# Ten places for expert matrices, two fixed pairs loaded ahead, and another place for the last pair's down matrices

**Profiler page.** How to read it: one execution, slowest core, us unless ns; L and a number is a source line. 1 busy time by engine, 2 the same in 40 slices (tenths; PEclk the granted TensorE clock), 3 DMA queues, 4 the chain that set the end, 5 groups by cost and what they waited for, 6 DMA issues and landing times.

```text
span 3056.7 us, 37576 instructions
## 1 busy us (share of the span) xinstructions
PE 2843.5 (93%) x15372; PEld 2046.1 (67%) x15372; DVE 1659.7 (54%) x2713; ACT 1024.3 (34%) x1640; POOL 18.7 (1%) x36
## 2 busy tenths in 40 slices
PE   7997888998888899999999999999999978899998
PEld 5875755334444478786567788886867755678887
DVE  5576755332222553439435345556899968453444
ACT  4336233110101332534424222235222265543343
POOL 0000000000000000000000000000000000000000
PEclk9998989999999999999999999999999989999999
DMA  8531004899999622220321345520222210222220
GB/s 302 185 113 56 3 3 175 363 427 428 428 428 428 253 88 78 83 83 29 110 83 49 138 169 208 195 76 28 83 89 83 92 47 28 89 105 97 97 83 28
DMA packets 138325, 453.03 MB, mean 148 GB/s; under 512 B 7232, under 2 KB 10944, under 8 KB 125760
## 3 DMA queue, kind: packets, MB, share of 16 engines
q1 hardware_dynamic: 129968, 434.38, 37.2%
q10 hardware_dynamic: 5904, 8.14, 0.8%
q0 software_dynamic: 2304, 8.39, 0.7%
HBM read 446.70 MB, written 4.19 MB: 148 GB/s over the span
## 4 chain that ended last, share of the span: by engine, by line
PE 72%; DVE 13%; DMA 10%; ACT 3%; issue 2%; SPq 0%; DVEq 0%; ACTq 0%
PE bank L476 16%; PE bank L478 16%; PE bank L477 16%; DMA A<-in_expert_w 9%; PE bank L2168 5%; PE bank L2811 3%; DVE A L3555 2%; DVE ring_parts L472 2%; PE bank L608 1%; PE bank L1544 1%; PE bank L2188 1%; PE bank L3452 1%; PE bank L490 1%; DMA ring<-in_w_in 1%; DVE small L3795 1%
## 5 line engine op out<-in xcount | busy, mean ns | idle before, releaser
L478 PE MATMUL bank<-A_parts,ring_parts 128*128 128x512 f32 (+1 forms) x992 | 388.5, 392 | 0.0
L472 DVE TENSOR_TENSOR ring_parts<-ring,A_parts 128x1024 fp32r<-128x1024 f32 x200 | 243.8, 1223 | 247.3 <-ACT A_parts L465 247.1
L465 ACT ACTIVATE A_parts<-ring 128x1024 fp32r<-128x1024 f32 x200 | 209.6, 1053 | 436.1 <-PE bank L478 418.5
L476 PE MATMUL bank<-A_parts 128*128 128x512 f32 x728 | 287.3, 395 | 3.4 <-DVE ring_parts L472 3.2
L477 PE MATMUL bank<-A_parts 128*128 128x512 f32 (+1 forms) x720 | 278.9, 387 | 0.0
L476 PE MATMUL bank<-h_parts,A_parts 128*128 128x512 f32 (+1 forms) x688 | 270.2, 393 | 2.5 <-DVE h_parts L2604 2.3
L477 PE MATMUL bank<-h_parts,A_parts 128*128 128x512 f32 x664 | 259.3, 391 | 0.0
L478 PE MATMUL bank<-h_parts,ring_parts 128*128 128x512 f32 x648 | 253.3, 391 | 0.0
L2168 PE MATMUL bank<-ring,A 128*64 128x512 f32 (+1 forms) x960 | 219.0, 594 | 34.1 <-DMA ring<-in_expert_w 21.2
L478 PEld LDWEIGHTS bank<-A_parts,ring_parts 128*128 128x128 f32 (+1 forms) x992 | 187.2, 189 | 40.2
L477 PE MATMUL bank<-ring_parts 128*128 128x512 f32 x512 | 200.5, 392 | 0.0
(11 more groups left out here) (692 smaller groups left out, 5223.4 us busy)
## 6 DMA issues: line engine op xcount, KB each, us to landing
ring<-in_expert_w SPq DMA_DIRECT2D x62, 2048.0 KB, 17.4
ring<-in_w_in SPq DMA_DIRECT2D x37, 2048.0 KB, 8.4
A<-in_expert_w SPq DMA_DIRECT2D x33, 2048.0 KB, 21.3
ring<-in_w_ada SPq DMA_DIRECT2D x24, 2048.0 KB, 12.3
ring<-in_w_ff SPq DMA_DIRECT2D x16, 2048.0 KB, 8.1
ring<-in_w_ffn_gate SPq DMA_DIRECT2D x5, 2048.0 KB, 7.8
ring<-in_w_ffn_up SPq DMA_DIRECT2D x5, 2048.0 KB, 7.7
ring<-in_w_o SPq DMA_DIRECT2D x4, 2048.0 KB, 7.8
```

The costliest lines, as they stand in the source:

```text
L465: act.activation(parts(s.shaped(high(s.q % 2))), s.raw(), ACT.Copy).then_inc(sem("split_high"), 1)
L472: eng.tensor_tensor(parts(s.raw()), s.raw(), parts(s.shaped(high(s.q % 2))), ALU.subtract)\
L476: pe.matmul(out, parts(w_high), parts(r_low), start=start, stop=False)
L478: return pe.matmul(out, parts(w_low), parts(r_high), start=False, stop=stop)
```

**Old kernel.**

| | before |
|---|---|
| time, median of 3 runs | 3059.04 us |
| the profiled execution: its own time | 3058.58 us |
| the profiled execution: span | 3056.7 us |
| TensorE matmul busy, share of the span | 2843.5 us, 93% |
| VectorE busy | 1659.7 us, 54% |
| ScalarE busy | 1024.3 us, 34% |
| mean granted TensorE clock, of full speed | 0.974 |
| chain that ended last: transfers | 10% of the span |
| of it the waits on expert matrices | 9% of the span |
| issues of expert matrices in the stage | 96 of 2048 KB |

**Reference program.**

```python
pg = jax.nn.softmax((xt @ wg + bg).astype(jnp.float32), axis=-1)
grp = jnp.argmax(pg, axis=-1)
el = (xt @ we + be).astype(jnp.float32).reshape(n, N_GROUPS, EXPERTS_PER_GROUP)
el_grp = jnp.take_along_axis(el, grp[:, None, None], axis=1)[:, 0]
top_logit, top_e = lax.top_k(el_grp, TOP_K)
gate = pg_top * jax.nn.softmax(top_logit, axis=-1)
...
def expert_block(args):
    xb, e = args
    return (jax.nn.silu(xb @ w1[e]) * (xb @ w3[e])) @ w2[e]
```

**Modification.** There are ten places instead of eight: gates and ups have two sets, one for even and one for odd pairs, and down has one set. `spare` is new, and the constants of the routing move to other tiles of A; three constant squares are dropped or folded into another and the scratch for dynamic DMA is set to 2048 bytes. Experts 0 to 3 are the first two pairs whatever the routing says, and eight of their matrices are asked for at earlier points (`scan_out`, `y_gdn`, `tile_ready`), two more around the routing. SyncE's order is now gates and ups of pair i + 2, then downs of pair i + 1. The number of pairs is rounded to an even one. The down matrices of the last pair go to the places of the even gates, after the last but one pair's gate matmuls. The heaviest-first sorting leaves out experts 0 to 3 instead of 0 and 1.

```diff
 N_UNEVEN = 4
+N_STATIC = 2
...
+        spare = sb("spare", [P, KD * 512])
...
-            for i, far in enumerate((1.0, -1.0)):
+            for i, far in enumerate((2.0, -2.0, 1.0, -1.0)):
...
-            step(dve.tensor_scalar(r_extra, r_fold, 15.0 - N_UNEVEN, CAP / 2.0, ALU.is_gt, ALU.mult))
-            step(dve.scalar_tensor_tensor(r_extra, r_fold, 15.0, r_extra, ALU.is_lt, ALU.mult))
+            step(dve.tensor_scalar(r_extra, r_fold, 16.0 - N_STATIC - N_UNEVEN, CAP / 2.0, ALU.is_gt, ALU.mult))
+            step(dve.scalar_tensor_tensor(r_extra, r_fold, 16.0 - N_STATIC, r_extra, ALU.is_lt, ALU.mult))
...
-            step(dve.tensor_scalar(n_pairs, iota[:, 0:8], 2.0, None, ALU.mult))
+            step(dve.tensor_scalar(n_pairs, iota[:, 0:8], 4.0, None, ALU.mult))
             step(dve.tensor_scalar(n_pairs, n_pairs, spill_end[:, 31:32], None, ALU.is_lt))
             step(dve.tensor_reduce(rank[:, 0:1], n_pairs, AX_X, ALU.add))
-            step(dve.tensor_scalar(pairs_i, rank[0:1, 0:1], float(N_EXP // 2), None, ALU.add))
-            step(dve.tensor_scalar(last_pair_i, rank[0:1, 0:1], float(N_EXP // 2 - 1), None, ALU.add))
+            step(dve.tensor_scalar(pairs_i, rank[0:1, 0:1], 2.0, float(N_EXP // 2), ALU.mult, ALU.add))
+            step(dve.tensor_scalar(halves_i, rank[0:1, 0:1], float(N_EXP // 4), None, ALU.add))
+            step(dve.tensor_scalar(halves_less_i, rank[0:1, 0:1], float(N_EXP // 4 - 1), None, ALU.add))
...
-        moe_w = lambda s, i: (ring[:, i, :] if s == 0 and i < 3 else
-                              ring[:, 3, :] if i == 0 else
-                              A[:, 8 * (i - 1):8 * i, :].rearrange("p a n -> p (a n)"))
+        flat = lambda ap: ap.rearrange("p a n -> p (a n)")
+        GATE_W = ((ring[:, 0, :], ring[:, 1, :]), (spare[:, :], flat(A[:, 32:40, :])))
+        UP_W = ((ring[:, 2, :], ring[:, 3, :]), (flat(h[:, :, :]), flat(A[:, 40:48, :])))
+        DOWN_W = (flat(A[:, 4:12, :]), flat(A[:, 24:32, :]))
+        into_w = lambda j, odd: (GATE_W, UP_W)[j][odd]
         rows_in = A[:, 16:18, :].rearrange("p a n -> p (a n)")
         rows_t = A[:, 20:22, :].rearrange("p a n -> p (a n)")
-        moe_y_hi = A[:, 28:30, :].rearrange("p a n -> p (a n)")
-        moe_y_lo = A[:, 30:32, :].rearrange("p a n -> p (a n)")
-        slot_hot, token_row = W(25), W(27)
+        moe_y_hi = A[:, 12:14, :].rearrange("p a n -> p (a n)")
+        moe_y_lo = A[:, 14:16, :].rearrange("p a n -> p (a n)")
+        slot_hot, token_row = W(2), W(3)
         COMB_BANK = (6, 0, 1, 7)
-        moe_first = lambda s: (h[:, :, :] if s == 0 else A[:, 38:46, :]).rearrange("p a n -> p (a n)")
         EVEN = ((0, slice(0, CAP)), (1, slice(CAP, P)))
         UNEVEN = tuple((i // 3, slice(32 * i, 32 * i + 32)) for i in range(4))
-        hid, gate_act, hid_t = W(24), W(26), W(23)
+        hid, gate_act, hid_t = W(0), W(1), W(23)
 
         def pairs(eng):
 
             eng.wait_ge(*seen("route_done", 1))
             return eng.value_load(pairs_i, min_val=N_EXP // 2, max_val=N_PAIR)
 
+        def halves(eng, less=False):
+
+            eng.wait_ge(*seen("route_done", 1))
+            if less:
+                return eng.value_load(halves_less_i, min_val=N_EXP // 4 - 1, max_val=N_PAIR // 2 - 1)
+            return eng.value_load(halves_i, min_val=N_EXP // 4, max_val=N_PAIR // 2)
+
         def moe_sync(sp):
             mats = [w[f"expert_w{i}"].rearrange(f"e (p k) n -> e p (k n)", p=P) for i in (1, 3, 2)]
 
-            def load(j, s, e):
-                sp.dma_start(moe_w(s, j), e).then_inc(sem(f"moe_w{j}{s}"), 16)
-
+            def load_into(j, odd, s, src):
+                sp.dma_start(into_w(j, odd)[s], src).then_inc(sem(f"moe_w{j}{s}{odd}"), 16)
+
+            def load_down(s, src):
+                sp.dma_start(DOWN_W[s], src).then_inc(sem(f"moe_w2{s}"), 16)
+
+            sp.wait_ge(*seen("scan_out", 2 * GN))
+            load_into(0, 1, 0, mats[0][2])
+            load_down(0, mats[2][0])
+            sp.wait_ge(*seen("y_gdn", GH))
+            load_down(1, mats[2][1])
+            load_into(0, 1, 1, mats[0][3])
             sp.wait_ge(sem("tile_ready"), L["out"][-1].first_tile + 4)
-            for s, j in ((0, 0), (1, 0), (0, 1), (0, 2), (1, 2)):
-                load(j, s, mats[j][s])
-            sp.wait_ge(sem("tok_out"), 16)
-            load(1, 1, mats[1][1])
-            sp.wait_ge(*seen("route_done", 1))
-            last = sp.value_load(last_pair_i, min_val=N_EXP // 2 - 1, max_val=N_PAIR - 1)
+            for j in range(2):
+                for s in range(2):
+                    load_into(j, 0, s, mats[j][s])
+            sp.wait_ge(*seen("tok_turned", 2 * TT))
+            load_into(1, 1, 0, mats[1][2])
+            less = halves(sp, less=True)
             sp.wait_ge(sem("route_table"), 1)
-
-            def experts(i):
-                return [sp.value_load(table_i[:, bass.ds(2 * i + s, 1)], min_val=0, max_val=N_EXP - 1)
+            load_into(1, 1, 1, mats[1][3])
+
+            def experts(at):
+                return [sp.value_load(table_i[:, bass.ds(at + s, 1)], min_val=0, max_val=N_EXP - 1)
                         for s in range(2)]
 
             def matrix(j, e):
                 return mats[j][bass.ds(e, 1), :, :].rearrange("e p n -> (e p) n")
 
-            def loads(j, es, after):
-                sp.wait_ge(sem(f"moe_{('gated', 'upped', 'downed')[j]}"), after)
+            def intos(odd, es, after):
+                for j in range(2):
+                    sp.wait_ge(sem(f"moe_{('gated', 'upped')[j]}"), after)
+                    for s in range(2):
+                        load_into(j, odd, s, matrix(j, es[s]))
+
+            def downs(es, after):
+                sp.wait_ge(sem("moe_downed"), after)
                 for s in range(2):
-                    load(j, s, matrix(j, es[s]))
-
-            es = experts(1)
+                    load_down(s, matrix(2, es[s]))
+
+            intos(0, experts(4), 1)
+            sp.wait_ge(sem("moe_downed"), 1)
             for s in range(2):
-                sp.dma_start(moe_first(s), matrix(0, es[s])).then_inc(sem(f"moe_first{s}"), 16)
-            loads(0, experts(2), 1)
-            loads(1, es, 1)
-            loads(2, es, 1)
-            with sp.Fori(2, last) as i:
-                es = experts(i)
-                loads(1, es, i)
-                loads(2, es, i)
-                loads(0, experts(i + 1), i + 1)
-            es = experts(last)
-            loads(1, es, last)
-            loads(2, es, last)
+                load_down(s, mats[2][2 + s])
+            intos(1, experts(6), 2)
+            downs(experts(4), 2)
+            with sp.Fori(1, less) as k:
+                for odd in range(2):
+                    intos(odd, experts(4 * k + 4 + 2 * odd), 2 * k + 1 + odd)
+                    downs(experts(4 * k + 2 + 2 * odd), 2 * k + 1 + odd)
+            es = experts(4 * less + 2)
+            sp.wait_ge(sem("moe_gated"), 2 * less + 1)
+            for s in range(2):
+                load_into(0, 0, s, matrix(2, es[s]))
 
         def moe_pool(pool):
...
-            def into(i, j, shares, weights=moe_w, loaded=None):
+            def into(i, j, odd, nth, shares):
 
                 if j == 0:
                     pe.wait_ge(sem("moe_rows_t"), i + 2)
                     pe.wait_ge(sem("moe_hid"), i + 1)
                 for s in range(2):
-                    pe.wait_ge(*(loaded(s) if loaded else (sem(f"moe_w{j}{s}"), 16 * i + 16 * j)))
+                    pe.wait_ge(sem(f"moe_w{j}{s}{odd}"), 16 * nth + 16)
                 for k in range(KD):
                     for s, own_ in shares:
                         mm = pe.matmul(bank[4 + j][own_, :], rows_t[:, k * P + own_.start:k * P + own_.stop],
-                                       weights(s, j)[:, k * T:(k + 1) * T], start=(k == 0), stop=(k == KD - 1))
+                                       into_w(j, odd)[s][:, k * T:(k + 1) * T], start=(k == 0), stop=(k == KD - 1))
                 mm.then_inc(sem(("moe_gated", "moe_upped")[j]), 1)
 
-            def down(i, shares):
+            def down(i, shares, places=DOWN_W, here=None):
 
                 pe.wait_ge(sem("moe_hid"), i + 1)
                 pe.wait_ge(sem("moe_added"), 8 * i)
@@ -2180,8 +2209,11 @@
                 pe.wait_ge(sem("moe_hid_t"), i)
                 pe.wait_ge(sem("moe_added"), 8 * i + 2)
                 for s in range(2):
-                    pe.wait_ge(sem(f"moe_w2{s}"), 16 * i)
-                wt = [moe_w(s, 2).rearrange("p (f n) -> p f n", f=4) for s in range(2)]
+                    if here is None:
+                        pe.wait_ge(sem(f"moe_w2{s}"), 16 * i)
+                    else:
+                        pe.wait_ge(sem(f"moe_w0{s}0"), here)
+                wt = [places[s].rearrange("p (f n) -> p f n", f=4) for s in range(2)]
                 for h_ in range(2):
                     for f in range(4):
                         for s, own_ in shares:
@@ -2191,24 +2223,25 @@
 
```

(111 more changed lines are left out.)

**Forecast.** The prediction took the expert matrices' transfers as the bound: downs landing at 991 us plus 27.4 us of work gave 1018 against 1014.7, about +3 us, hence 3061.5 us, range 3050 to 3071.

**Outcome.** New time over old: 1.0025, so close to no change.

The changed kernel takes 3067.74 us (median of 12 runs, 3064.77 to 3070.73) against 3059.25 us (12 runs, 3057.24 to 3062.31) for the kernel before: ratio 1.0025, 95% interval 1.0018 to 1.0032. It is 8.5 us slower.

What follows compares the result with a forecast made beforehand.

Steps and rivals of the forecast that it cites:

- the stage is bound by the transfers: From 646 to 1003 us, expert matrices at 428 GB/s set the pace: 30.6 us a pair against TensorE's 27.4 us.
- the up matmuls of the kernel before wait some 22 us for their matrices: In 646 to 1003 us, the up matmuls of a pair were said to wait some 22 us for their transfers.
- The sum: Last down matmuls at 1018 us against 1014.7 in the kernel before, about +3 us.
- the early loads shorten the stream: Before 492 us, matrices load early: three more on the chip, 14.7 us of transfer, less some 5 us of empty queue.
- transfers are served in the order of issue: In the matrix queue, downs wait behind the next pair's gates and ups; serving them earlier would win up to 12 us.
- the critical landing: Near the stage's end, the last but one pair's downs land at 991 us, counted from 558.1 with the queue full.
- the allowance for gaps: In the count of transfers to the last but one pair's downs, 4 us carried over: 987 became 991.
- a pair of work, 27.4 us: After the last but one pair's downs land, TensorE has a whole pair, 27.4 us, until the last down matmuls.
- the last pair's downs in the places of even gates: At the stage's end, these matrices land near 1001 us, in good time; their new place buys nothing.
- experts 2 and 3 might overflow: In the fixed early pair, an expert beyond 64 tokens adds two more pairs, 61 us, giving 3120 us.
- the most likely case: For the whole kernel, a time within 0.2% of the kernel before, chance 0.58.
- the less likely case: For the whole kernel, slower than the kernel before by over 0.2%, chance 0.22.

**Why the prediction was near, and where it fell short.**

The main cause of the 8.5 us is the order in which SyncE asks for the matrices. SyncE's one queue serves the transfers in the order of issue, and in the changed kernel the down matrices (downs) of a pair stand in it behind the gates and ups of the next pair. The last landing that TensorE waits for came 9.7 us earlier than before (993.4 against 1003.1 us), but it was now that of the last but one pair's downs, with 28.9 us of work behind it, where 11.6 us followed the last ups in the kernel before: -9.7 + 17.3 = +7.6 us at the start of the last down matmuls. With nothing changed in the changed kernel but the order, downs first, it took 3057.11 us, 4.3 us less than the kernel before measured together with it, and the last down matmuls again started 11.6 us after the last landing. With the downs asked for between gates and ups, it took 3060.74 us, 0.7 us more than the kernel before.

Step by step:

- That the stage is bound by the transfers, at 30.6 us for a pair against 27.4 us of TensorE's work, held. 96 matrices moved, at 424 GB/s in 646 to 1003 us.
- That the up matmuls of the kernel before wait some 22 us for their matrices: misread. 22.7 us is the time from the issue of those matrices to their landing. TensorE itself waited for them 11 times in 646 to 1003 us, 1.3 us at most, and for gates 12 times, 2.2 us at most. The sum doesn't use the 22 us.
- That the early loads shorten the stream: held. The forecast counted 14.7 us for three matrices less some 5 us of empty queue, 9.7 us; the stream ended near 1000.9 us instead of 1010.9.
- That transfers are served in the order of issue: held. From one landing of downs at 962.8 us, three doubles (two matrices of one kind, 9.8 us each) and a gather of token rows (1.2 us), 30.6 us, give 993.4 us for the next, as measured. The Trainium skill, "DMA: Bandwidth & Descriptors", section "Queues, rings and completion order", says that each of the 16 engines consumes the descriptors of a ring in ring order, and warns that completion as a whole is not guaranteed to follow it; with 2 MB transfers the trace agrees with the first and shows no departure of the kind that the warning allows for.
- That the critical landing would be the last but one pair's downs, at 991 us: mechanism right, 2.4 us short (it landed at 993.4). 0.9 us of it is the later start (the first gates were asked for at 559.02 and not 558.14 us). The other 1.5 us is the allowance for gaps, the time by which the real stream lags behind a count of full transfers: it was taken as 4 us and would have had to be 5.5. For the kernel before the same count was 6.1 us short, and the prediction gave no reason for carrying over only 4 of them; with all 6.1 and the later start the landing would come out at 994.0, within 0.6 us of the measured one.
- That a pair of work, 27.4 us, follows it: mis-sized by 1.4 us. It was 28.7 us from the start of those down matmuls to that of the last, because the first of them took 8.43 us instead of 7.1. The 27.4 us had been read from a pair at full clock, and the prediction put the cost of a lower clock at nothing. After the wait of 4.21 us in front of those matmuls the granted clock was 0.50 in 993 to 996 us, the 1.2 GHz level. Over 646 to 1003 us it was 0.94, and 1.00 in the kernel before. In the pairs ahead of it this cost nothing that the traces show: TensorE then waited for the next transfers anyway, and these kept landing 30.6 to 30.7 us apart.
- That the last pair's downs in the places of even gates bring nothing: held. With the last pair's downs put back in the places of the other downs, and nothing else changed, the kernel took 3068.37 us against 3067.74, each at 1.0025 of the kernel before.
- That experts 2 and 3 might overflow, at the price of 61 us: it did not come about; there are 16 pairs.

The sum was about +3 us: 991 + 27.4 = 1018.4, which is 3.7 us behind 1014.7 before rounding. The terms above add 0.9 + 1.5 + 1.4 to the 3.7, 7.5 in all, against the 7.6 us by which the last down matmuls start later in the profiles. The spans of the two profiles differ by 6.5 us and the medians by 8.5; single profiles scatter by this much, and the difference stays unassigned. The forecast called the most likely case a change within 0.2% and gave 0.22 to a slower kernel beyond that; it was slower by 0.25% (0.18 to 0.32), so the less likely case came about. The direction and the path were foreseen, and the size of the loss was more than twice the sum.

What stays open: the 0.9 us by which the stage starts later. In the five profiled kernels that carry the change, whose programs are the same up to that point, the stage started at 551.35 to 555.72 us, against 550.87 in the one profile of the kernel before, so 0.9 us is less than this scatter. All five also land the input x 1.4 to 1.6 us later (its transfer took 9.75 to 9.96 us against 8.35). Nothing was run to isolate that, and it is not needed for the explanation of the 6.7 us inside the stage. What the early loads bring by themselves was not run either.

**What to carry to other kernels.**

When a queue is served in order and the stage is bound by it, what counts is the critical landing plus the work behind it, not the end of the stream: list, for each transfer, how far ahead of the end it lands and how much work must follow, and place the one with the most work furthest ahead. More buffers let the less urgent transfers be asked for earlier, and in a single queue that puts them in front of the urgent ones. A new order needs a changeover that keeps the queue filled; here the queue ran empty in one, for an estimated 6 us.

**What the runs showed of the hardware.**

- More idle time of TensorE in shorter waits went with a higher granted clock than less idle time in longer ones. The figures are means over a stretch in which the clock is at one of its two levels, 2.4 and 1.2 GHz; 1.00 is 2.4 GHz throughout. In 646 to 1003 us the kernel before waited 32.3 us for transfers and 11.7 us for VectorE, 44.0 us in 35 waits of at most 2.2 us, and was granted 1.00; the changed kernel waited 33.9 us in 12 waits of at most 4.3 us and was granted 0.94. The waits of the changed kernel and of the kernel before, in that stretch (engine, line, waited for: us in total, times, longest us):

```profile
PE bank L2220 <- DMA A<-in_expert_w: 33.9, 12, 4.3
```

```profile
PE bank L2168 <- DMA ring<-in_expert_w: 21.2, 12, 2.2
PE bank L2188 <- DVE A L2235: 11.7, 12, 1.0
PE bank L2168 <- DMA A<-in_expert_w: 11.1, 11, 1.3
```

- Within the changed kernel, down matmuls of the same shape and number (32) took 7.1 us, at full clock, after waits of 1.25 to 1.40 us, and 8.4 to 10.1 us after waits of 3.56 to 4.35 us. The last wait of the changed kernel, and the clock behind it:

```profile
993.54 8.43 PE L2220 MATMUL bank<-A 128*64 128x512 f32 x32 [4.21 <-DMA A<-in_expert_w]
```

```profile
993.00:996.00 3.00, 2.46 (x6) 0.85 (x8) 0.00 (x0) 0.00 (x0) 0.00 (x0) 0.50 1.00 426
```

- The length of the last wait alone does not decide it. In the kernel that asks for the downs first, gate matmuls after a wait of 1.96 us took 8.78 us; in the kernel before, gate matmuls of the same shape and number after 1.99 us took 7.09 us. What else of TensorE's activity ahead of them made the difference was not isolated. First the kernel with the downs first, then the kernel before:

```profile
961.08 8.78 PE L2207 MATMUL bank<-ring,A 128*64 128x512 f32 x32 [1.96 <-DMA ring<-in_expert_w]
```

```profile
810.50 7.09 PE L2168 MATMUL bank<-ring,A 128*64 128x512 f32 x32 [1.99 <-DMA ring<-in_expert_w]
```
